# Two waits ahead of the loads of the second weight slab and of x's later chunks

## The chip, the cores and the metric

The kernel runs on one core of one Trainium2 chip. The metric is the device time of one execution in microseconds; the number quoted for a kernel is the median of several runs.

## What is computed

A trunk of two layers over 512 frames of width 1024, float32. Layer 0 mixes tokens by gated linear attention, layer 1 by chunked softmax attention with a learned position bias; each is followed by a SwiGLU channel mixer, and each of the four sub-layers ends in a layer norm of `alpha * x + sublayer(x)`. Cut to what matters here, the very start of layer 0:

```python
def reference(x, gla_w_in, ...):
    h = x
    for i in range(DEPTH):
        y = gla_mixer(h, ...) if i % 3 == 0 else rpa_mixer(h, ...)
        h = layer_norm(DEEPNORM_ALPHA * h + y, ln_g[i, 0], ln_b[i, 0])
        h = layer_norm(DEEPNORM_ALPHA * h + swiglu(h, ffn_w_in[i], ffn_w_out[i]), ln_g[i, 1], ln_b[i, 1])
    return h

def gla_mixer(x, w_in, ...):
    q, k, v, r, g_low = jnp.split(x @ w_in, [...], axis=-1)
    ...
```

The first thing computed is `v = x @ w_in[:, v columns]`, with 1024 rows of `w_in` to be summed over.

## The kernel before, in words

Each float32 product is made of three TensorE products in a reduced format. A weight or activation `a` is split into `hi`, its rounded copy, and `lo = a - hi`; the product is hi times hi, hi times lo and lo times hi. ScalarE makes most `hi` parts by copying, VectorE or GpSimd the `lo` parts by subtracting, and TensorE takes both.

The weights come as a stream of slabs of 128 x 1024 floats (512 KB), two to a pair. SyncE loads the pairs in order into two raw buffers (`raw`, L173), from which the splits are made into a ring of four (`w_hi`, `w_lo`). x arrives transposed in `x_t`, as eight chunks of 128 x 512 floats (256 KB each); its splits are `t_hi` and `t_lo`. In the first product one slab holds the weight rows that belong to two chunks of x: its first 512 columns belong to chunk 2k and its last 512 to chunk 2k + 1.

The start is laid out by hand so that TensorE can begin on a small piece. `FIRST` (L486) lists four transfers of 256 KB in order: the first half of slab 0, chunk 0 of x, the second half of slab 0, chunk 1 of x, each with a semaphore of its own, `first_full[0]` to `first_full[3]`:

```python
FIRST = [(True, 0, slice(0, HALF)), (False, 0, slice(0, SEQ)),
         (True, 1, slice(HALF, SLAB)), (False, 1, slice(0, SEQ))]
```

The work before and around the change, by engine, in the program's order:

- SyncE (L570 and on) issues the two halves of slab 0 (L578), then the whole of slab 1 (L579, 512 KB, semaphore `raw_full[0]`). It waits for `first_full[3]` (L580) and then issues the second pair, slabs 2 and 3 (L581, issued from L573, 1 MB), three small loads (L582 to L584), and the rest of the stream (L585 and on), each pair when its raw buffer is free.
- ScalarE (L612 and on; the part that matters begins at L868) issues chunks 0 and 1 of x (L870), then chunks 2 to 7 in three transfers of 512 KB (L872, semaphores `x_full`). Then it waits for each half of slab 0 and makes its `hi` part (L875, L876). The build puts the load of ScalarE's function table in front of the first of these. Then it splits slab 1 (L880, through `split_hi`, L638) and x's chunks 2 and 3 (L883), chunks 4 and 5, slab 2, chunks 6 and 7, slab 3.
- VectorE (L1738 to L1748) makes the `hi` of x's chunks 0 and 1 (L1741) as they land, the `lo` of each half of slab 0 (L1743) and of the two chunks (L1747), then the `lo` parts of slabs 1 to 3 (L1751) and of x's later chunks (L1759).
- TensorE runs five matmuls of zeros and one shorter one as a warm-up (L2277, L2278). It then takes the first slab half by half, in six rounds of four matmuls of 512 columns (L2088), each round waiting for its operand (L2098 to L2103). Slabs 1 and 2 follow in the same way, and from slab 3 on the products are made in threes (L2057 to L2059).

A row of the first four transfers, as it lies in one of the 128 partitions, is 512 floats (2 KB). A row of slab 1 is 1024 floats (4 KB), and so is a row of two chunks of x.

Of the kernel before, what the change touches and what calls it, by code (L numbers as in the profile page):

```python
# [104 lines left out]
def place_of(n):  # L105

    for b in (FFN_IN[0], FFN_IN[1]):
        if b <= n < b + TAIL:
            return n - TAIL
        if b - TAIL <= n < b:  # L110
            return n + TAIL
    return n


def down_layer(n):

    for f in range(DEPTH):
        if FFN_OUT[f] <= n < FFN_OUT[f] + DOWN:
            return f
    return None  # L120


def down_runs(first):

    runs = []
    for g in range(first, min(first + 4, BLOCKS)):
        if runs and runs[-1][0] == g // JF:
            runs[-1][2] += 1
        else:
            runs.append([g // JF, g % JF, 1, g - first])  # L130
    return runs
# [21 lines left out]
def build_program(nc, a):  # L153
    ctx = ExitStack()
    with ctx:
# [13 lines left out]
        def sem(name):  # L169
            return ctx.enter_context(nc.semaphore(name))  # L170
# [84 lines left out]
        def raw_pair(slot):  # L255

            return raw[:, slot, :, :] if slot < RAWS else more_raw[:, slot - RAWS, :, :]
# [3 lines left out]
        def operand_at(name, first, end, at):  # L261
            return first, end, sb_at(name, [P, end - first, SEQ // 2], F32R, region + at * KB)

        FIRST_PARTS = ((0, 4, 76, 80), (4, 6, 44, 46), (6, JF, 48, 71))
        op_his = [[operand_at(f"first_hi{i}", j0, j1, hi) for i, (j0, j1, hi, _) in enumerate(FIRST_PARTS)],
                  [operand_at("odd_hi", 0, JF, 53)], [operand_at("even_hi", 0, JF, 71)]]
        op_los = [[operand_at(f"first_lo{i}", j0, j1, lo) for i, (j0, j1, _, lo) in enumerate(FIRST_PARTS)],
                  [operand_at("odd_lo0", 0, 7, 64), operand_at("odd_lo1", 7, JF, 84)],
                  [operand_at("even_lo0", 0, 9, 44), operand_at("even_lo1", 9, JF, 82)]]
# [89 lines left out]
        first_full = [sem(f"first_full{i}") for i in range(4)]  # L359
# [198 lines left out]
        def weight_blocks(s):  # L558

            _, t, hd = unit(s)  # L560
            if hd == 0:
                return slice(t + 1, t + 1 + 5 * t + 1, 5)
            return slice(15 - 5 * t, 15 + t + 1, 6)
# [6 lines left out]
        @block.sync  # L570
        def _(sp):
            def load_pair(pair, slot):
                sp.dma_start(raw[:, slot, :, :], a["stream"][pair]).then_inc(raw_full[slot], 16)  # L573


            for i, (of_slab, j, cols) in enumerate(FIRST):
                if of_slab:
                    sp.dma_start(raw[:, 0, 0, cols], a["stream"][0][:, 0, cols]).then_inc(first_full[i], 16)  # L578
            sp.dma_start(raw[:, 0, 1, :], a["stream"][0][:, 1, :]).then_inc(raw_full[0], 16)  # L579
            sp.wait_ge(first_full[3], 16)  # L580
            load_pair(1, 1)  # L581
            sp.dma_start(wg_raw[:, :, :], a["w_gate_down"]).then_inc(small_full, 16)  # L582
            sp.dma_start(w_up[:, :], a["w_gate_up"]).then_inc(small_full, 16)
            sp.dma_start(b_gate[:, :], a["b_gate"]).then_inc(small_full, 16)  # L584
            for pair in range(RAWS, SLABS // 2):  # L585
                slot, n = SLOTS[pair], place_of(2 * pair)
                f = down_layer(n)
                if HELD[pair] is not None:
                    sp.wait_ge(hi_done, 2 * HELD[pair] + 2)
                    sp.wait_ge(lo_done, 2 * HELD[pair] + 2)  # L590
                if f is None:
                    sp.dma_start(raw_pair(slot), a["stream"][pair]).then_inc(raw_full[slot], 16)
                    continue
                for p, j, blocks, at in down_runs(2 * (n - FFN_OUT[f])):
                    if slot >= RAWS:
                        sp.wait_ge(slab_done, FFN_OUT[f])
                    if p in SUM_READY:
                        sp.wait_ge(summed[f], 16 * SUM_READY[p])
                    array, which = SOURCES[p]
                    sp.dma_start(raw_pair(slot).rearrange("p a c -> p (a c)")[:, at * HALF:(at + blocks) * HALF],  # L600
                                 a[array][f, which, :, j * HALF:(j + blocks) * HALF]).then_inc(raw_full[slot], 16)
            for t in range(TILES - 1):
                sp.wait_ge(normed[3], t + 1)
                sp.dma_start(a["out"][t * P:(t + 1) * P, :], h[:, t, :]).then_inc(out_full, 16)
            for half in range(2):
                sp.wait_ge(normed[3], TILES + half)
                cols = slice(half * HALF, (half + 1) * HALF)
                sp.dma_start(a["out"][(TILES - 1) * P:, cols], h[:, TILES - 1, cols]).then_inc(out_full, 16)
            sp.wait_ge(out_full, 16 * (TILES + 1))
# [3 lines left out]
        def _(act):  # L613
# [254 lines left out]
            for i, (of_slab, j, cols) in enumerate(FIRST):  # L868
                if not of_slab:
                    act.dma_start(x_t[:, j, cols], a["x_t"][:, j, cols]).then_inc(first_full[i], 16)  # L870
            for i in range(3):
                act.dma_start(x_t[:, 2 * i + 2:2 * i + 4, :], a["x_t"][:, 2 * i + 2:2 * i + 4, :]).then_inc(x_full[i], 16)  # L872
            for i, (of_slab, j, cols) in enumerate(FIRST):
# [1816 lines left out]
```

## Time and profile before

| | |
|---|---|
| median of 3 runs | 1132.55 us (1132.28 to 1132.69) |
| the profiled execution's own time | 1132.14 us |
| its span, first to last instruction | 1130.4 us |
| TensorE busy in the span | 1120.2 us, 99% |
| VectorE, ScalarE, GpSimd busy | 784.6, 569.8, 325.6 us |
| mean granted TensorE clock | 0.999 |

Times in a profile are microseconds from the span's start. The engines are PE (TensorE's matmuls), PEld (its weight loads), DVE (VectorE), ACT (ScalarE), POOL (GpSimd), SP (SyncE); a letter q behind a name is the engine's own queue of instructions, on which DMAs are issued. A line of the timeline gives the start, the duration, the engine, the line of the kernel, the operation with its output and inputs, how many instructions are merged into the line, and in brackets how long the engine stood idle before it and what released it. The ends of matmuls are modelled: neighbours overlap, and the distance between their starts is their pace.

### The profile page before, as it was taken

To read this page: it belongs to the slowest core of one execution; us is meant where nothing else is said; L and a number is where in the kernel's file an instruction comes from. 1 tells how busy PE (TensorE), PEld (TensorE's weight loads), DVE (VectorE), ACT (ScalarE), POOL (GpSimd) and SP (SyncE) were. 2 spreads that over 40 slices of the span, in tenths; PEclk is the share of its full clock that TensorE was granted. 3 is DMA by queue.
4 is the path that set the end of the run, shared out by engine and by line. 5 is a ranking of instruction groups with operands and counts; after the bars stand their busy time and mean duration, and the time that the engine had idled before them with its cause. 6 is when DMAs were issued, how large, how long until landed. Compare 5 with 4: busy or idle time off the path is not lost.

```text
span 1130.4 us, 18412 instructions
## 1 busy us (share of the span) xinstructions
PE 1120.2 (99%) x6828; PEld 994.7 (88%) x6828; DVE 784.6 (69%) x1263; ACT 569.8 (50%) x926; POOL 325.6 (29%) x215
## 2 busy tenths in 40 slices
PE   9999999999999999999999999999999999999997
PEld 7888888989999999888887787778989999998886
DVE  5070163798888885998604676766878888868987
ACT  4345144244555556555515565772445555556553
POOL 1538525142222112000445343551412222230001
PEclk9999999999999999999999999999999999999999
DMA  6433314076897764654332212132159879827551
GB/s 227 167 150 112 112 38 149 13 271 164 273 279 211 245 182 175 234 197 170 108 112 75 95 47 94 48 150 75 38 191 279 237 248 280 214 74 298 189 193 75
DMA packets 34459, 183.35 MB, mean 162 GB/s; under 512 B 3152, under 2 KB 7376, under 8 KB 20704
## 3 DMA queue, kind: packets, MB, share of 16 engines
q1 hardware_dynamic: 19472, 122.27, 30.1%
q0 software_dynamic: 8448, 46.14, 15.8%
q10 hardware_dynamic: 6480, 14.17, 3.5%
q8 instruction: 36, 0.59, 0.2%
q14 instruction: 23, 0.19, 0.0%
HBM read 180.46 MB, written 51.38 MB: 205 GB/s over the span
## 4 chain that ended last, share of the span: by engine, by line
PE 96%; DVE 1%; issue 1%; DMA 1%; ACT 0%; POOL 0%; SPq 0%; DVEq 0%; POOLq 0%; ACTq 0%
PE bank L2057 29%; PE bank L2059 29%; PE bank L2058 29%; PE bank L2509 2%; PE bank L2493 2%; PE bank L2140 1%; PE bank L2088 1%; PE bank L2530 1%; PE bank L2529 1%; DMA s_raw<-stream 1%; PE bank L2338 1%; DVE s_w_lo L1330 1%; PE bank L2331 0%; PE bank L2346 0%; PE bank L2324 0%
## 5 line engine op out<-in xcount | busy, mean ns | idle before, releaser
L2057 PE MATMUL bank<-s_t_hi,s_w_hi 128*128 128x256 f32 (+1 forms) x832 | 264.4, 318 | 0.0
L2058 PE MATMUL bank<-s_t_lo,s_w_hi 128*128 128x256 f32 (+1 forms) x832 | 262.8, 316 | 0.0
L2059 PE MATMUL bank<-s_t_hi,s_w_lo 128*128 128x256 f32 (+1 forms) x832 | 262.8, 316 | 0.0
L1179 POOL TENSOR_TENSOR s_w_lo<-s_raw,s_w_hi 128x1024 fp32r<-128x1024 f32 x64 | 160.1, 2512 | 180.3 <-ACT s_w_hi L638 180.3
L638 ACT ACTIVATE s_w_hi<-s_raw 128x1024 fp32r<-128x1024 f32 x107 | 111.3, 1057 | 114.6 <-PE bank L2059 90.5
L2059 PEld LDWEIGHTS bank<-s_t_hi,s_w_lo 128*128 128x128 f32 x832 | 158.6, 191 | 10.2
L2057 PEld LDWEIGHTS bank<-s_t_hi,s_w_hi 128*128 128x128 f32 x832 | 158.7, 191 | 9.7 <-issue 0.2
L2058 PEld LDWEIGHTS bank<-s_t_lo,s_w_hi 128*128 128x128 f32 x832 | 158.7, 191 | 9.4
L1216 POOL TENSOR_TENSOR s_w_lo<-s_raw,s_w_hi 128x512 fp32r<-128x512 f32 x36 | 67.2, 1866 | 274.3 <-ACT s_w_hi L768 274.3
L2057 PE MATMUL bank<-s_t_hi,s_w_s_hi 128*128 128x256 f32 x432 | 122.4, 283 | 0.0
L2059 PE MATMUL bank<-s_t_hi,s_w_s_lo 128*128 128x256 f32 x432 | 122.2, 283 | 0.0
L2058 PE MATMUL bank<-s_t_lo,s_w_s_hi 128*128 128x256 f32 x432 | 122.2, 283 | 0.0
L2057 PE MATMUL bank<-s_w_hi,s_t_hi 128*128 128x512 f32 x264 | 104.2, 395 | 0.0
L2059 PE MATMUL bank<-s_w_hi,s_t_lo 128*128 128x512 f32 x264 | 102.9, 390 | 0.0
L2058 PE MATMUL bank<-s_w_lo,s_t_hi 128*128 128x512 f32 x264 | 102.8, 389 | 0.0
L2057 PEld LDWEIGHTS bank<-s_t_hi,s_w_s_hi 128*128 128x128 f32 x432 | 82.9, 192 | 0.1
L2058 PEld LDWEIGHTS bank<-s_t_lo,s_w_s_hi 128*128 128x128 f32 x432 | 82.9, 192 | 0.0
L2059 PEld LDWEIGHTS bank<-s_t_hi,s_w_s_lo 128*128 128x128 f32 x432 | 82.9, 192 | 0.0
L1187 POOL TENSOR_SCALAR s_var_eps<-s_variance 128x1 f32<-128x1 f32 x15 | 4.9, 324 | 244.5 <-ACT s_squared L672 244.5
L1330 DVE TENSOR_TENSOR s_w_lo<-s_raw,s_w_hi 128x1024 fp32r<-128x1024 f32 x40 | 48.9, 1222 | 28.5 <-ACT s_w_hi L638 14.1
L2059 PEld LDWEIGHTS bank<-s_w_hi,s_t_lo 128*128 128x128 f32 x264 | 49.6, 188 | 10.5
L2057 PEld LDWEIGHTS bank<-s_w_hi,s_t_hi 128*128 128x128 f32 x264 | 49.6, 188 | 10.1 <-DVE s_t_lo L1336 0.2
(246 smaller groups left out, 2489.0 us busy)
## 6 DMA issues: line engine op xcount, KB each, us to landing
s_raw<-stream SPq DMA_DIRECT2D x75, 1024.0 KB, 4.8
sums<-down POOLq DMA_DIRECT2D x12, 2816.0 KB, 20.9
s_more_raw<-sums SPq DMA_DIRECT2D x12, 1024.0 KB, 4.9
sums<-sums POOLq DMA_DIRECT2D x4, 2816.0 KB, 12.9
s_raw<-down SPq DMA_DIRECT2D x8, 1024.0 KB, 4.9
s_ln_gb<-ln_gb ACTq DMA_DIRECT2D x4, 1024.0 KB, 7.0
s_more_raw<-down SPq DMA_DIRECT2D x4, 1024.0 KB, 7.5
s_raw<-sums SPq DMA_DIRECT2D x4, 1024.0 KB, 4.9
```

Of the source, the lines that this page charges most:

```text
L638: nc.scalar.activation(w_parts(n, cols)[0], raw_pair(SLOTS[pair])[:, n % 2, cols], ACT.Copy).then_inc(hi_done, new)
L1179: nc.gpsimd.tensor_tensor(lo, raw_pair(SLOTS[place // 2])[:, n % 2, cols], hi.bitcast(F32), ALU.subtract).then_inc(lo_done, new)
L1216: nc.gpsimd.tensor_tensor(w_lo[:, up_at, HALF:], raw[:, slot, 1, HALF:], w_hi[:, up_at, HALF:].bitcast(F32), ALU.subtract).then_inc(lo_don ...
L1330: nc.vector.tensor_tensor(lo, raw_pair(SLOTS[place // 2])[:, n % 2, cols], hi.bitcast(F32), ALU.subtract).then_inc(lo_done, new)
L2057: nc.tensor.matmul(out, l_hi, r_hi, start=start, stop=False, skip_group_check=skip)
L2058: nc.tensor.matmul(out, l_hi, r_lo, start=False, stop=False, skip_group_check=skip)
L2059: return nc.tensor.matmul(out, l_lo, r_hi, start=False, stop=stop, skip_group_check=skip)
L2088: last = nc.tensor.matmul(bank[bank_of(0, t)][:, :], x, w, start=(k == 0 and low_x + low_w == 0), stop=False)
L2140: last = nc.tensor.transpose(bank[banks[t][half]][:, k * P:(k + 1) * P], src[:, t, (4 * half + k) * P:(4 * half + k + 1) * P], ident[:, :])
L2338: last = nc.tensor.matmul(bank[GLA_O_BANKS[t][hd // 2]][:, (hd % 2) * GLA_DV:(hd % 2 + 1) * GLA_DV], g_am[:, t % 2, hd * P:(hd + 1) * P], ...
L2493: last = nc.tensor.matmul(bank[2 + hd][:, score_columns(t)], qk[q][rows, toks], qk[k][rows, keys], start=(i == 0), stop=(i == 2))
L2509: last = nc.tensor.transpose(bank[4 + hd][:, at:at + P], r_p[:, s % 4, j * P:(j + 1) * P], ident[:, :])
```

## The change

On SyncE two waits are put ahead of the issue of slab 1, and on ScalarE the same two ahead of the issues of x's chunks 2 to 7. Both engines go on when the first half of slab 0 and chunk 0 of x have landed. Nothing else is edited.

```diff
@@ -576,6 +576,8 @@
             for i, (of_slab, j, cols) in enumerate(FIRST):
                 if of_slab:
                     sp.dma_start(raw[:, 0, 0, cols], a["stream"][0][:, 0, cols]).then_inc(first_full[i], 16)
+            sp.wait_ge(first_full[0], 16)
+            sp.wait_ge(first_full[1], 16)
             sp.dma_start(raw[:, 0, 1, :], a["stream"][0][:, 1, :]).then_inc(raw_full[0], 16)
             sp.wait_ge(first_full[3], 16)
             load_pair(1, 1)
@@ -868,6 +870,8 @@
             for i, (of_slab, j, cols) in enumerate(FIRST):
                 if not of_slab:
                     act.dma_start(x_t[:, j, cols], a["x_t"][:, j, cols]).then_inc(first_full[i], 16)
+            act.wait_ge(first_full[0], 16)
+            act.wait_ge(first_full[1], 16)
             for i in range(3):
                 act.dma_start(x_t[:, 2 * i + 2:2 * i + 4, :], a["x_t"][:, 2 * i + 2:2 * i + 4, :]).then_inc(x_full[i], 16)
             for i, (of_slab, j, cols) in enumerate(FIRST):
```

## Rows read from the trace of the kernel before

**Rows 1.** The page: busy time, share of the span and instructions of each engine.

```profile
PE 1120.2 (99%) x6828; PEld 994.7 (88%) x6828; DVE 784.6 (69%) x1263; ACT 569.8 (50%) x926; POOL 325.6 (29%) x215
```

**Rows 2.** The chain of waits, 0 to 24 us: start, duration, what.

```profile
1.70 8.45 DMA s_raw<-stream
...
10.26 1.06 ACT s_w_hi L638
11.32 0.53 ACT s_t_hi L883
...
11.99 11.19 PE bank L2088 x48
```

**Rows 3.** The timeline, 0 to 12 us, all engines.

```profile
0.80 0.86 SPq L578 DMA_DIRECT2D s_raw<-stream  x2
...
1.70 0.43 SPq L579 DMA_DIRECT2D s_raw<-stream  x1
1.71 1.62 ACTq L872 DMA_DIRECT2D s_x_t<-x_t  x3
...
3.36 1.28 ACT L876 ACT_TABLE_LOAD   x1 [3.36 <-issue]
...
5.30 0.63 ACT L876 ACTIVATE s_w_hi<-s_raw 128x512 fp32r<-128x512 f32 x1 [0.66 <-DMA s_raw<-stream]
...
5.47 0.43 DVE L1741 CAST s_t_hi<-s_x_t 128x512 fp32r<-128x512 f32 x1 [3.47 <-DMA s_x_t<-x_t]
...
6.04 1.17 PE L2088 MATMUL bank<-s_w_hi,s_t_hi 128*128 128x512 f32 x4 [0.31 <-ACT s_w_hi L876]
...
7.71 0.33 SPq L573 DMA_DIRECT2D s_raw<-stream  x1
```

**Rows 4.** The DMA view, 0 to 6 us: packets by size.

```profile
DMA packets 468, 0.89 MB, mean 148 GB/s; under 512 B 35, under 2 KB 35, under 8 KB 468
```

**Rows 5.** DMA issues, whole span: count, KB each, median us to landing.

```profile
s_raw<-stream SPq DMA_DIRECT2D x75, 1024.0 KB, 4.8
...
s_more_raw<-sums SPq DMA_DIRECT2D x2, 256.0 KB, 2.6
```

**Rows 6.** The timeline of TensorE's groups of four matmuls around 11.99 us.

```profile
9.79 1.07 PE L2088 MATMUL bank<-s_w_lo,s_t_hi 128*128 128x512 f32 x4
...
10.70 1.07 PE L2088 MATMUL bank<-s_w_hi,s_t_lo 128*128 128x512 f32 x4
...
11.99 1.16 PE L2088 MATMUL bank<-s_w_hi,s_t_hi 128*128 128x512 f32 x4 [0.22 <-ACT s_t_hi L883]
...
12.98 1.07 PE L2088 MATMUL bank<-s_w_lo,s_t_hi 128*128 128x512 f32 x4
```

**Rows 7.** The timeline of ScalarE at 50 us: the first and last of three issues.

```profile
50.60 0.33 ACTq L895 DMA_DIRECT2D s_norm_g<-norm_g  x1
...
51.45 0.53 ACTq L653 DMA_DIRECT2D s_ln_gb<-ln_gb  x1
```

**Rows 8.** The timeline of TensorE's warm-up, from narrow windows, which start a new line each.

```profile
1.38 1.22 PE L2277 MATMUL bank<-s_g_am 128*128 128x256 f32 x2 [1.38 <-DVE s_g_am L1735]
...
2.81 1.49 PE L2277 MATMUL bank<-s_g_am 128*128 128x256 f32 x3
3.24 1.49 PE L2277 MATMUL bank<-s_g_am 128*128 128x256 f32 x3
...
4.92 0.59 PE L2277 MATMUL bank<-s_g_am 128*128 128x256 f32 x2
5.13 0.38 PE L2277 MATMUL bank<-s_g_am 128*128 128x256 f32 x1
```

**Rows 9.** Windows at the end, TensorE: stretch, length, busy (instructions), granted clock, DMA.

```profile
1123.00:1126.00 3.00, 0.16 (x1) 1.00 0.43 175
1126.00:1127.80 1.80, 0.00 (x0) 1.00 0.00 0
1127.80:1130.40 2.60, 0.00 (x0) 0.51 0.54 202
```

## The prediction

> **What bounds the kernel now.** I read the page first. TensorE is busy for 99% of the span [rows 1], so nearly every microsecond by which its real work starts later is a microsecond at the end, unless a later stall takes it up. So the question is when TensorE starts and where it stalls in the first 20 us, which is all that the change touches. The chain of waits for that stretch [rows 2] names the load of the second slab: issued at 1.70, it releases ScalarE at 10.26, which makes the slab's high part, then x's second block, and from 11.99 TensorE runs through. Read alone, this says that the second slab is late and that putting it later still would hurt. The timeline [rows 3] shows what lies ahead of it: TensorE already starts on the first half slab at 6.04, released by ScalarE's conversion at 5.30, which waited for the half slab's landing; VectorE's conversion of x's first chunk at 5.47 waited for that chunk. So two things matter: the start at 6.04, and the stall before 11.99. How large the stall is, TensorE's groups of four matmuls tell [rows 6]: 9.79 to 10.70 is 0.91 us, the pace without a stall; 10.70 to 12.98 is 2.28 us for two groups, against 1.82. The stall and its refill cost 0.46 us. Behind it there is almost nothing: of the 10.2 us in which TensorE is idle, 1.4 lie before the warm-up [rows 8], 7.2 after the last matmul at 1123.16 [rows 9] and 0.5 are named above, so about 1.1 us remain for the whole rest, and a shift at 12 us should reach the end.
>
> **The change, part by part.** The new waits let go when both first transfers have landed. VectorE starts on x's chunk at 5.47 at the landing of the later one [rows 3], so I call this moment T1 = 5.46.
>
> *Does T1 come earlier when the other loads are held back?* That is what the edit could gain. In the first 6 us the DMA engines moved 468 packets and 0.89 MB, 35 of them tiny [rows 4]. The other 433 at 2,048 bytes make 0.887 MB, the whole amount. The first four transfers (half slabs and single chunks of x) have rows of 2 KB; the second slab and x's later chunks have rows of 4 KB. So not one packet of what the change holds back had moved before 6 us, half a microsecond after T1. They stood in their queues behind the first four, which the change leaves as they are. I take T1 unchanged. Bounds: not later, since nothing is put ahead of them; at the earliest 0.80 plus 2.6, the time of a 256 KB load when little else runs [rows 5], so 3.4. The value nearest to the row is 5.46.
>
> By the Trainium skill's page "DMA: Bandwidth & Descriptors" (Anatomy of one DMA) a transfer takes some 2.0 us plus its bytes over 436 GB/s; the two loads together (0.52 MB) would land at about 4.0 by that estimate, and the sum below would be +1.1 instead of +2.5. The trace does not agree: the two had the queues' heads to themselves and landed at 5.3 and 5.46 [rows 3].
>
> *SyncE.* The second slab's issue moves from 1.70 to 5.46 and ends at 5.89 (0.43 as before). Behind it stands the wait for x's second chunk, after which the second pair was issued at 7.71 [rows 3]; that chunk's transfer is untouched, so the pair and the three small loads behind it keep their times. Cost on this queue: nothing, covered by the 1.8 us up to 7.71.
>
> *ScalarE.* Here is the cost. Three issues of x's later chunks took 1.62 us, from 1.71 to 3.33, and the table load of 1.28 us followed at once, at 3.36 [rows 3]. Both lay in the time before the landing, at no cost. They stand, in the program's order, between the new waits and the first conversion, so they now come after T1. Three issues: 1.62 as here, or 1.38 as later from 50.60 to 51.98 [rows 7]; three at that group's shortest, 0.33, would be 1.0, the lower bound. I take 1.5. The first conversion then starts at 5.46 + 1.5 + 0.03 + 1.28 + 0.02 = 8.29 instead of 5.30: **+2.99 us**. TensorE follows 0.74 behind as before (5.30 to 6.04), at 9.03. VectorE's low parts hang on the same conversion and move with it; the second half slab and second chunk have landed by 7.71 and wait for nothing.
>
> *What of it is given back.* TensorE's work on the first slab took 6.04 to 11.61 (10.70 + 0.91). It would now end at 14.60, and the second slab's parts must be there by then. The held-back loads are issued at 5.46 to 7.0, while the DMA engines are still busy with the second half slab and chunk until about 7.7 [rows 3], so they hardly run dry and the slab lands near 10.2 as before. At the latest it takes its old 8.45 us [rows 2] from 5.46: landed at 13.9, converted (1.06 and 0.53) by 15.6, a stall of about 1.0 in place of the old 0.38 before 11.99. At best there is no stall, as where 1 MB from the same stream lands in 4.8 us [rows 5]: 10.3, and ScalarE, whose two half conversions end at about 9.5, has the second slab and x's block ready by 12, with 2.6 us to spare. The old transfer's 8.45 us were mostly spent queued behind the first four, so I take the near end: the stall goes, **-0.46 us**. x's last chunks and the second pair caused no stall before; they arrive when they did, and are needed 2.5 us later.
>
> The sum is 2.99 - 0.46 = **+2.5 us**. The profiled execution took 1132.14 us (its span of 1130.4 and 1.7 around it), so it would take 1134.7; it lies 0.41 below the median of 1132.55, on which the same +2.5 gives **1135.1 us**. A measurement of this kernel can tell about 0.2%, 2.27 us, from no change: the forecast lies just beyond that.
>
> **The rivals.**
>
> *A, TensorE's clock falls in the longer gap (slower, more than forecast).* The warm-up matmuls start 0.43 us apart at 2.81 and 3.24 and 0.21 apart at 4.92 and 5.13 [rows 8]: the engine ran at 1.2 GHz and rose to 2.4 at about 4.9, after 3.5 us of busy time from 1.38 [rows 8]. (The granted clock's column reads 1.00 there and does not show it.) The change stretches the idle time after the warm-up, 0.31 us before 6.04 [rows 3], from 5.73 to 9.03: 3.3 us. At the end of the trace the last matmul ends at 1123.16; the granted clock is still 1.00 up to 1127.8, and falls to 0.51 over the last stretch [rows 9], so 4.6 us of idleness were bridged once. That speaks against a fall within 3.3. If it falls, the 3.5 us at half pace come again and cost half of that, 1.75: +4.3 us, **1136.8**.
>
> The skill's page "TensorE: Matmul & The Clock Gate" (section "HAM oscillation") warns that idle gaps between bursts of matmuls send the engine back to the lower clock; by that rule this rival would decide. The trace shows the fall at its end, only after the longer idle stretch.
>
> *B, the first two loads land sooner with nothing behind them (not slower).* Every 0.1 us that T1 gains comes off the sum; below T1 = 5.2 the result is within 0.2%. For it: in these 6 us the engines moved 148 GB/s [rows 4], while 1 MB of the same stream later lands in 4.8 us [rows 5], 218 GB/s with all its latency; something at the start is slow, and a shorter queue might help. Against it: rows 4. With T1 at 4.6 the sum is +1.7, **1134.2**; at its bound of 3.4 it is +0.5. It never becomes a gain that could be measured: for -2.27 the loads would have to land at 0.7, before their issue.
>
> *C, the table load does not wait behind the issues.* If it ran before T1, the first conversion would start 0.16 + 1.5 later than at 5.30, and without the stall +1.2 would remain, **1133.8**. Against it: it started when the last issue ended, not sooner, though ScalarE had been idle until then [rows 3].
>
> **How the numbers follow.** The forecast has 0.62, A 0.15, B 0.15, C 0.06; 0.02 is left for a gain by something that no row shows. Of the forecast's own 0.62, 0.07 lies below 2.27 us (issues as short as their lower bound: +2.0). So slower is 0.55 + 0.15 = 0.70, same 0.07 + 0.15 + 0.06 = 0.28, faster 0.02. The range reaches from 1133.9 (B down to T1 of about 4.3) to 1137.0 (A, with 0.2 for the median's spread); it leaves out C, the rest of B, and a late second slab together with A.
>
> **What would show it.** Right: ScalarE's first half-slab conversion near 8.3, preceded without a gap by three issues and a table load that begin at T1; TensorE's first real matmul near 9.0; its groups of four 0.91 apart with no break where 11.99 was; the rest of the trace shifted by 2.5 us. T1 well below 5.4 would show B. Matmuls of 512 columns 0.43 apart after 9.0 would show A. A table load before T1 would show C. A stall of TensorE near 14.6 would show that the second slab is late. The prediction is wrong outright if the first real matmul starts before 8.0 or the shift is taken up somewhere behind 20 us.

## The result, and the profile after

The changed kernel takes **1136.12 us** (median of 7 runs, 1135.89 to 1137.52) against 1132.38 for the kernel before (7 runs, 1131.97 to 1132.69): 3.7 us more, a ratio of 1.0034 (95% interval 1.0024 to 1.0045). The profiled execution took 1136.16 us, with a span of 1134.3; the one of before took 1132.14.

The chain of waits of the changed kernel, 0 to 30 us (start, duration, what), has ScalarE where the second slab's load stood [rows 2]:

```profile
0.79 4.40 DMA s_x_t<-x_t
...
5.27 0.36 ACTq L876
...
5.66 0.46 ACTq L876
...
6.15 0.45 ACTq L876
...
6.63 1.28 ACT L880
...
7.92 0.64 ACT s_w_hi L880
...
8.61 18.24 PE bank L2092 x72
```

The wait ends at 5.2, three issues follow, then the table load, then the first conversion. TensorE starts its real work at 8.61 instead of 6.04. From there its own instructions are the chain: the link from the slab's load, through ScalarE, to 11.99 is gone. (The changed kernel's lines stand 2 lines lower on SyncE and 4 lower behind ScalarE's waits: L880 is the old L876, L2092 the old L2088.)

The timeline of TensorE, 5 to 18 us, in groups of four matmuls (start, duration of the group, line, form), is to be read by the distance of the starts, as in [rows 6]:

```profile
5.81 0.60 PE L2282 MATMUL bank<-s_g_am 128*128 128x128 f32 x2
8.61 1.21 PE L2092 MATMUL bank<-s_w_hi,s_t_hi 128*128 128x512 f32 x4 [2.20 <-ACT s_w_hi L880]
9.64 1.89 PE L2092 MATMUL bank<-s_w_lo,s_t_hi 128*128 128x512 f32 x4
11.33 1.89 PE L2092 MATMUL bank<-s_w_hi,s_t_lo 128*128 128x512 f32 x4
13.03 1.11 PE L2092 MATMUL bank<-s_w_hi,s_t_hi 128*128 128x512 f32 x4
13.98 1.08 PE L2092 MATMUL bank<-s_w_lo,s_t_hi 128*128 128x512 f32 x4
14.90 1.07 PE L2092 MATMUL bank<-s_w_hi,s_t_lo 128*128 128x512 f32 x4
15.81 1.07 PE L2092 MATMUL bank<-s_w_hi,s_t_hi 128*128 128x512 f32 x4
```

Two groups take 1.69 and 1.70 us where the pace is 0.91: they ran at about half clock. The windows of TensorE (stretch, length, busy with instructions, granted clock, DMA) show it outright:

```profile
6.24:9.65 3.41, 1.21 (x6) 1.00 0.85 214
9.65:13.06 3.41, 3.41 (x10) 0.50 1.01 406
13.06:20.00 6.94, 6.94 (x32) 1.00 0.81 313
```

The granted clock was 0.50, 1.2 GHz, from 9.65 to 13.06, and 2.4 GHz again behind it. The engine had stood idle for 2.20 us before 8.61, and the fall came only 1.0 us after it had begun to work again. Ahead of the gap it had hardly been at full clock: in this execution the last warm-up matmul of 256 columns took 0.63 us, where the trace of before has 0.38 [rows 8].

```profile
5.38 0.63 PE L2281 MATMUL bank<-s_g_am 128*128 128x256 f32 x1
```

So the profiled execution's account is: start, 8.61 - 6.04 = +2.57. Five steps from the first group to the sixth cost 14.90 - 8.61 = 6.29 us, against 10.70 - 6.04 = 4.66 before: +1.63 by the half clock. Behind the sixth group the break of [rows 6] is gone: 14.90 to 15.81 is 0.91, and the 0.46 are given back. Together +3.7, the difference of the medians. (The two profiled executions differ by 4.0; the other 0.3 lie outside this stretch.)

### The profile page after: what moved, and what is told of

Same layout as the page of the kernel before. It is cut to its first block, busy times and chain, and to the rows that moved or that the text cites. A ratio compares the mean times of both kernels' runs of the same rounds, so it can differ in the third digit from the quotient of the medians.

```text
span 1134.3 us, 18414 instructions
## 1 busy us (share of the span) xinstructions
PE 1122.3 (99%) x6828; PEld 996.3 (88%) x6828; DVE 784.8 (69%) x1263; ACT 569.9 (50%) x926; POOL 325.7 (29%) x215
## 4 chain that ended last, share of the span: by engine, by line
PE 94%; issue 2%; DVE 2%; DMA 1%; ACT 1%; ACTq 0%; POOL 0%; DVEq 0%; POOLq 0%; SPq 0%
PE bank L2061 28%; PE bank L2062 28%; PE bank L2063 28%; PE bank L2513 2%; PE bank L2497 2%; PE bank L2092 2%; PE bank L2144 1%; DVE s_w_lo L1334 1%; PE bank L2534 1%; PE bank L2533 1%; DMA s_more_raw<-down 1%; PE bank L2342 1%; PE bank L2335 0%; PE bank L2350 0%; DMA s_x_t<-x_t 0%
```

## The experiments

The medians stand beside those of the kernel before from the same batch (1132.28 for the first four runs, 1132.39 for the next three, 1132.24 for the last).

**Only SyncE waits.** The changed kernel without ScalarE's two waits:

```diff
-            act.wait_ge(first_full[0], 16)
-            act.wait_ge(first_full[1], 16)
```

> Only SyncE waits; ScalarE issues and loads its table as before the change. Theory (the cost is ScalarE's issues and table load moved behind the landing, plus the clock fall that the longer gap brings): TensorE's first real matmul within 0.3 us of 6.0, no clock fall after it, and a time within 0.6 us of the kernel before, about 1132.4. Rival (the second slab, issued later, arrives late): it landed at 11.07 in the changed kernel against 10.15; if its arrival sets the time, the stall ahead of the second slab grows by about 0.9 us and the time is about 1133.3.

Measured: 1134.55 us, ratio 1.0023 (1.0014 to 1.0032). The theory falls on this side: this wait costs 2.3 us by itself. TensorE started at 6.11, as expected; its first group took 1.15 us (6.11 to 7.26) instead of 1.01, the following ones 0.91, full pace. The loss is a stall ahead of the second slab, as in the rival, but larger than the rival had it. The timeline of this run:

```profile
5.59 0.33 SPq L581 DMA_DIRECT2D s_raw<-stream  x1
...
10.90 1.07 PE L2090 MATMUL bank<-s_w_hi,s_t_lo 128*128 128x512 f32 x4
...
12.56 1.06 ACT L640 ACTIVATE s_w_hi<-s_raw 128x1024 fp32r<-128x1024 f32 x1 [4.70 <-DMA s_raw<-stream]
...
14.28 1.17 PE L2090 MATMUL bank<-s_w_hi,s_t_hi 128*128 128x512 f32 x4 [2.31 <-ACT s_t_hi L885]
15.28 1.08 PE L2090 MATMUL bank<-s_w_lo,s_t_hi 128*128 128x512 f32 x4
```

The slab, issued at 5.59, landed just before ScalarE's conversion at 12.56, and TensorE stood idle for 2.31 us. The windows of this run show the DMA engines full meanwhile (the last two figures are their mean busy share and GB/s):

```profile
6.30:9.60 3.30, 3.30 (x16) 1.00 1.03 389
9.60:13.00 3.40, 2.36 (x11) 1.00 1.05 434
```

With the engines full, what was issued late was moved late: x's six chunks, issued from 1.7 on the other queue, had their turn first. From 6.5 to 9.5 us ScalarE's queue (q10) moved 1.12 MB and SyncE's (q1), on which the slab stood, 0.05 (packets, MB, share of the engines):

```profile
q10 hardware_dynamic: 318, 1.12, 98.9%
q1 hardware_dynamic: 17, 0.05, 4.1%
```

The clock held across the 2.31 us of idle time in this profile: 14.28 to 15.28 is the full pace of a first group. Three of the eleven executions took 1135.75 to 1136.06 us at a mean granted clock of 0.997, the other eight 1134.23 to 1134.58 at 0.998 or 0.999. It may be that the clock fell in those three; no trace shows it.

**Only ScalarE waits.** The changed kernel without SyncE's two waits:

```diff
-            sp.wait_ge(first_full[0], 16)
-            sp.wait_ge(first_full[1], 16)
```

> Only ScalarE waits; the second slab is issued at 1.7 as before the change. Theory: the whole loss is here, first real matmul near 8.6, half clock for some 3.4 us after it, 1135.8 to 1136.4. Rival (SyncE's late issue carries part of it): 1135 or less, with the first real matmul clearly before 8.4.

Measured: 1136.01 us, ratio 1.0035 (1.0021 to 1.0049). As the theory had it: first real matmul at 8.82, and half clock again in the window from 9.6 to 13.0:

```profile
6.30:9.60 3.30, 0.81 (x4) 0.98 1.04 390
9.60:13.00 3.40, 3.40 (x9) 0.51 1.03 408
```

This median is the middle of five executions that lie far apart, from 1134.37 (mean granted clock 0.999) to 1137.34, so its tenths say little; the profiled one is the median itself.

ScalarE's waits alone cost 3.7 us, SyncE's alone 2.3, and both together 3.7. They do not add: a slab that comes late is not missed by a TensorE that starts late.

**The table load ahead of the wait.** The changed kernel with a copy of one column in front of ScalarE's waits:

```diff
+            act.wait_ge(am_zeroed, 1)
+            nc.scalar.activation(variance[:, 0:1], g_am[:, 0, 0:1], ACT.Copy)
             act.wait_ge(first_full[0], 16)
             act.wait_ge(first_full[1], 16)
```

> The changed kernel with a copy of one column ahead of ScalarE's waits, so that the table load of 1.28 us runs before the landing. Theory: first conversion at the landing (5.2) plus the issues (1.33), TensorE at about 7.3, no stall ahead of the second slab; if the clock holds over the shorter gap 1133.2, if it falls 1134.9. Rival (the table load is not on the path): first real matmul stays at 8.6 and the time at 1136.1.

Measured: 1133.39 us, ratio 1.0013 (1.0004 to 1.0022). One copy gives back 2.7 us of the 3.7 (2.6 when each median is taken against its own batch). The timeline, ScalarE and then TensorE:

```profile
1.71 1.28 ACT L874 ACT_TABLE_LOAD   x1 [1.71 <-PEq L2688]
...
5.28 1.33 ACTq L878 DMA_DIRECT2D s_x_t<-x_t  x3
6.65 1.15 ACT L882 ACTIVATE s_w_hi<-s_raw 128x512 fp32r<-128x512 f32 x2 [3.44 <-issue]
...
7.33 1.20 PE L2094 MATMUL bank<-s_w_hi,s_t_hi 128*128 128x512 f32 x4 [1.44 <-ACT s_w_hi L882]
8.37 1.07 PE L2094 MATMUL bank<-s_w_lo,s_t_hi 128*128 128x512 f32 x4
9.28 1.07 PE L2094 MATMUL bank<-s_w_hi,s_t_lo 128*128 128x512 f32 x4
```

The load moves to 1.71 and the start to 7.33, 1.28 sooner than in the changed kernel; the idle time is 1.44 us instead of 2.20, and the clock holds (9.28 - 8.37 = 0.91). The theory had no stall ahead of the second slab; a small one is there, as the groups start at 12.00, 13.09 and 14.09, 0.27 us more than the pace. Two of the eleven executions took 1134.93 and 1135.15 us, near the 1134.9 that was expected for a fallen clock; their mean granted clocks, 0.998 and 0.999, do not settle it.

**A longer warm-up.** The changed kernel with

```diff
-WARM = 5
+WARM = 10
```

> The changed kernel with ten instead of five warm-up matmuls, so that TensorE is busy for most of the gap. Theory (1.6 us of the loss is the half clock after the gap): full clock from the first real matmul at 8.6 on, time about 1134.4, 1.7 below the changed kernel. Rival (the clock is lost for another reason, or costs nothing at the end): half clock again or full clock with the time still at 1136.1.

Measured: 1134.41 us, ratio 1.0020 (1.0011 to 1.0029), to the tenth what was expected. TensorE starts no sooner, at 8.67 by its timeline, but from a gap of 0.88 us and at full clock:

```profile
8.67 1.19 PE L2092 MATMUL bank<-s_w_hi,s_t_hi 128*128 128x512 f32 x4 [0.88 <-ACT s_w_hi L880]
9.70 1.08 PE L2092 MATMUL bank<-s_w_lo,s_t_hi 128*128 128x512 f32 x4
10.62 1.07 PE L2092 MATMUL bank<-s_w_hi,s_t_lo 128*128 128x512 f32 x4
```

1136.12 - 1134.41 = 1.7 us (1.6 when each median is taken against its own batch) is the half clock's share in the medians, beside the 1.63 read from the profile. What remains, 2.1 us, is the late start less the old stall.

**Holding back without a blocked ScalarE.** Both queues hold the same loads, but ScalarE issues its three behind its first conversion:

```diff
-            act.wait_ge(first_full[0], 16)
-            act.wait_ge(first_full[1], 16)
-            for i in range(3):
-                act.dma_start(x_t[:, 2 * i + 2:2 * i + 4, :], ...).then_inc(x_full[i], 16)
             for i, (of_slab, j, cols) in enumerate(FIRST):
                 if of_slab:
                     act.wait_ge(first_full[i], 16)
                     nc.scalar.activation(w_hi[:, 0, cols], raw[:, 0, 0, cols], ACT.Copy).then_inc(first_hi, 1)
+                    if j == 0:
+                        act.wait_ge(first_full[1], 16)
+                        for k in range(3):
+                            act.dma_start(x_t[:, 2 * k + 2:2 * k + 4, :], ...).then_inc(x_full[k], 16)
```

> Both queues hold the same loads back until the first pair has landed, but ScalarE issues its three behind its first conversion, with the table loaded before. This is the holding back by itself, without a blocked ScalarE. Theory (in the changed kernel the late second slab is only covered by the late start): TensorE starts near 6.0, and the second slab and x's second block, landing near 11.1 to 11.5 as in the changed kernel, leave a stall of 0.8 to 1.5 us where it was 0.38; 1133.0 to 1133.8. Rival (holding back frees the engines for what is needed first and would pay if ScalarE were not blocked): 1132.3 or less.

Measured: 1133.37 us, ratio 1.0009 (1.0000 to 1.0018). The median lies in the theory's range, though the interval reaches down to no change. TensorE started at 6.09, and the stall is 1.05 us where it was 0.22 [rows 6], by the timeline's bracket:

```profile
5.49 0.43 DVE L1745 CAST s_t_hi<-s_x_t 128x512 fp32r<-128x512 f32 x1 [3.48 <-DMA s_x_t<-x_t]
...
6.09 1.83 PE L2092 MATMUL bank<-s_w_hi,s_t_hi 128*128 128x512 f32 x4
7.76 1.08 PE L2092 MATMUL bank<-s_w_lo,s_t_hi 128*128 128x512 f32 x4
...
13.55 1.16 PE L2092 MATMUL bank<-s_w_hi,s_t_hi 128*128 128x512 f32 x4 [1.05 <-ACT s_t_hi L887]
```

Not all of this profile's loss is the slab's. From the sixth group to the eighth it took 3.12 us (11.43 to 14.55) against 2.28 before, 0.84 more; but the first group took 1.67 us (6.09 to 7.76) against 1.01, at half pace, because the clock had not yet risen at the end of the warm-up. That is another 0.66, and the profiled execution (1133.69) lies 0.3 above the median.

The first of the lines answers a second question. Nothing but the first four transfers was issued until then, and x's first chunk still landed only just before 5.49, as in the kernel before at 5.47 [rows 3]. In this execution holding back gained nothing for the start of TensorE.

**The first pair alone.** The changed kernel with the waits moved up between the first and the second of the first transfers on each queue, so that the second half slab and x's second chunk are held back too:

```diff
                 if of_slab:
                     sp.dma_start(raw[:, 0, 0, cols], ...).then_inc(first_full[i], 16)
-            sp.wait_ge(first_full[0], 16)
-            sp.wait_ge(first_full[1], 16)
+                    if j == 0:
+                        sp.wait_ge(first_full[0], 16)
+                        sp.wait_ge(first_full[1], 16)
```

and the same on ScalarE.

> The changed kernel with the second half slab and x's second chunk held back as well, so that the first two loads have the DMA engines to themselves. It measures how early they can land. Theory (they had their queues' heads before, and what is slow is the start itself): not before 4.8, against 5.46 in the kernel before and 5.2 in the changed one. Rival (sharing made them slow): 4.2 or sooner. The second half then lands late, so the time is not of use.

Measured in one execution (1135.61 us): VectorE's conversion started at 4.75.

```profile
4.75 0.43 DVE L1747 CAST s_t_hi<-s_x_t 128x512 fp32r<-128x512 f32 x1 [2.74 <-DMA s_x_t<-x_t]
```

A little sooner than the theory's 4.8, far from the rival's 4.2. Against this the first two landed some 0.5 us later with the second pair behind them (5.2, changed kernel) and 0.7 later with everything behind them (5.46, before), each in one execution; 3.9 of the 4.7 us from issue to landing are there without any other load in flight. The clock fell in this run too, here before the real work began at 8.72, after 3.05 us of idle time:

```profile
4.80:8.10 3.30, 0.88 (x5) 1.00 0.54 143
8.20:11.50 3.30, 2.78 (x7) 0.50 0.97 372
```

**The second slab by halves.** The kernel before, without the change; the second slab and x's chunks 2 and 3 are loaded and split in halves, as the first slab is. The core of the edit, on ScalarE (VectorE and TensorE follow suit, SyncE loads the two halves):

```diff
-                if i == 0:
-                    split_hi(1)
+            act.wait_ge(out_full, 16)
+            nc.scalar.activation(w_hi[:, 1, 0:HALF], raw[:, 0, 1, 0:HALF], ACT.Copy).then_inc(first_hi, 1)
+            act.wait_ge(rows_full, 16)
+            nc.scalar.activation(t_hi[:, 2:3, :], x_t[:, 2:3, :], ACT.Copy).then_inc(x_hi, 1)
...
```

> The kernel before, without the change, with the second slab and x's chunks 2 and 3 loaded and split in halves as the first slab is, so that TensorE needs only half of them at 11.6. Theory (the 0.46 us stall ahead of the second slab comes from the landing of the whole): no break between the groups of four around 11.6, time 0.3 to 0.5 below the kernel before. Rival (ScalarE's added pieces or the fourth issue delay the first conversion): a start later than 6.1 and no gain.

Measured: 1132.12 us, ratio 0.9999 (0.9990 to 1.0008). The break is gone from the timeline, 11.07 to 11.98 to 12.89:

```profile
6.25 1.34 PE L2103 MATMUL bank<-s_w_hi,s_t_hi 128*128 128x512 f32 x4
7.44 1.08 PE L2103 MATMUL bank<-s_w_lo,s_t_hi 128*128 128x512 f32 x4
...
11.07 1.07 PE L2103 MATMUL bank<-s_w_hi,s_t_lo 128*128 128x512 f32 x4
...
11.98 1.07 PE L2103 MATMUL bank<-s_w_hi,s_t_hi 128*128 128x512 f32 x4
...
12.89 1.07 PE L2103 MATMUL bank<-s_w_lo,s_t_hi 128*128 128x512 f32 x4
```

but the rival took part: the fourth issue delayed the table load and so the start, by 0.2 us. Another 0.18 went in the first group, which took 1.19 us (6.25 to 7.44) against 1.01, as the clock rose late. The median is 0.27 us lower, and with an interval of 1 us to either side no gain can be told.

**The same with late issues.** As the last run, with x's chunks 4 to 7 issued behind the first conversion:

```diff
-            for i in range(1, 3):
-                act.dma_start(x_t[:, 2 * i + 2:2 * i + 4, :], ...).then_inc(x_full[i], 16)
...
                     nc.scalar.activation(w_hi[:, 0, cols], raw[:, 0, 0, cols], ACT.Copy).then_inc(first_hi, 1)
+                    if j == 0:
+                        for k in range(1, 3):
+                            act.dma_start(x_t[:, 2 * k + 2:2 * k + 4, :], ...).then_inc(x_full[k], 16)
```

> As the run with the second slab by halves, but ScalarE issues x's chunks 4 to 7 behind its first conversion, so that the table load ends before the landing again. Theory (the 0.2 us by which that run started later came from the fourth issue and the table load behind it): first real matmul at 6.0 to 6.1, no break around 11.6, 0.4 to 0.6 below the kernel before, 1131.8 to 1132.0. Rival (the later issue of chunks 4 to 7 makes them late): a stall of TensorE behind 17 us and a time at or above the kernel before.

Measured: 1132.37 us, ratio 1.0000 (0.9991 to 1.0009): inconclusive. In its profile there is no stall behind 6.23, so the rival falls, but x's first chunk landed late in that execution and the start was 6.23 again. Whether either version is 0.3 us better than the kernel before stays open; the spread of the first landings is as large as that.

## Why the prediction was right, and where it was off

The direction, the place and most of the size were right, and the measured time lies in the range, between the forecast of 1135.1 and rival A's 1136.8. What happened is the forecast's mechanism with rival A on top; the range held it because its upper end was A's price, and a start that came sooner than forecast made up for a part of A. Point by point:

- **T1 unchanged.** Right within 0.25 us, but not for its reason. T1 was 5.2 to 5.3 in the changed kernel and in two runs built on it, 5.49 in the run that held the same loads back without blocking ScalarE, and 5.37 to 5.66 in the five profiles in which fewer loads or none were held back. A gain of some 0.25 us is likely, and not shown. The step took it that loads which stand in their queues, with no packet moved, take nothing from those in front. The first lines of the DMA view, 0 to 5.2 us, of the kernel before and of the changed one, speak against that:

```profile
DMA packets 357, 0.67 MB, mean 128 GB/s; under 512 B 32, under 2 KB 32, under 8 KB 357
DMA packets 446, 0.84 MB, mean 161 GB/s; under 512 B 37, under 2 KB 37, under 8 KB 446
```

The engines moved 0.84 to 0.86 MB by then in all four profiles that hold the loads back on both queues behind the first four, and 0.63 to 0.70 in the five others. The effect is shown, its cause is not. The estimate of a landing at about 4.0 went by a formula that the Trainium skill's page "DMA: Bandwidth & Descriptors" (Anatomy of one DMA) gives for transfers issued by GpSimd; these were issued by SyncE and ScalarE, and even alone they landed at 4.72.

- **ScalarE: three issues and the table load behind the wait, +2.99.** Right, and shown by the run with the early table. The size was 2.57: T1 0.25 sooner, and the issues took 1.33 us, not 1.5.
- **The stall of 0.46 given back.** Right: 14.90 to 15.81.
- **SyncE costs nothing, and the second slab lands near 10.2 as before.** Wrong in its grounds. The slab landed at about 11.1 (ScalarE's conversion at 11.18, which waited for it), and in the run with SyncE's waits alone it cost 2.3 us. The step counted what stands behind the wait on SyncE's queue and took it that the DMA engines hardly run dry and serve the slab at its old place. Where SyncE alone waits, x's chunks took that place. Where both wait, the engines did run low: x's second chunk landed by 6.50 instead of 7.71, so that the second pair, too, was issued sooner, and the loads issued from 5.27 on were slow to start. The lines of the changed kernel, and then the windows from 5.5 to 9.5 us of the kernel before and of the changed one:

```profile
6.50 0.33 SPq L573 DMA_DIRECT2D s_raw<-stream  x1
...
11.18 1.06 ACT L640 ACTIVATE s_w_hi<-s_raw 128x1024 fp32r<-128x1024 f32 x1 [2.10 <-DMA s_raw<-stream]
...
5.50:9.50 4.00, 3.69 (x18) 1.00 1.00 383
...
5.50:9.50 4.00, 1.80 (x8) 1.00 0.77 198
```

The engines moved 198 GB/s where it had been 383; the run that holds the loads back without blocking ScalarE has 198 as well. In the sum it did no harm only because ScalarE's delay covers it, as the bound of 13.9 had allowed.

- **Rival A, the clock.** This is the step that failed. It got 0.15, because 4.6 us of idleness had been bridged at the end of the trace [rows 9]. One stretch bridged is no bound for another: here the clock fell behind a gap of 2.2 us, after work had resumed. It measured 1.63 us where the rival's price was 1.75. The Trainium skill's page "TensorE: Matmul & The Clock Gate" (section "HAM oscillation") warns that idle gaps between bursts of matmuls lead back to the lower clock. The trace of the changed kernel agrees: the granted clock was 0.50 from 9.65 to 13.06. The profile with SyncE's waits alone does not, as 2.31 us of idle time passed there without a fall.
- **Rival B** took part with 0.25 us at most, the sooner T1.
- **Rival C** falls: the table load ran at 6.63, behind the issues.

Forecast and outcome differ by 1.0 us: the clock adds 1.6, the sooner start takes off 0.4, and the median of before is 0.2 lower than the one that the forecast was added to.

## What to carry to other kernels

A wait on an engine's queue delays everything behind it in program order: here three DMA issues and a table load that had filled idle time before the landing. Before holding loads back, look whether they take anything from what they are held back for (here some 0.25 us for the first two, and that not surely), and whether the DMA engines stay busy while they wait. Where a change lengthens TensorE's idle time after its warm-up, the warm-up should grow with it: a fall of the clock can be a second bill, here 1.6 us, and an earlier table load or a longer warm-up avoided it in the profiles.

## What the runs showed that was not expected

- The clock fell after 2.20, 2.49 and 3.05 us of idle time behind the warm-up, and held in the profiles with 1.44 and 0.88 us. It also held across the 2.31 us of the run with SyncE's waits alone, and for 4.6 us at the end of the trace of before [rows 9]. Idle time alone does not tell when it falls.
- The same warm-up does not bring the clock up at the same time in every execution. It rose at about 4.9 us in the trace of before [rows 8], and in the run that holds the loads back without blocking ScalarE so late that the first group of real work, begun at 6.09, still ran at half pace.
- Loads that only stand in their queues slow those in front of them: with them held back, x's second chunk landed by 6.50 instead of 7.71. TensorE had no use for that here.
- The two waits' costs overlap almost wholly: 2.3 and 3.7 us alone, 3.7 together.
- What holds the first loads up is mostly the start itself: 256 KB on each queue, with nothing else in flight, landed 3.9 us after issue (4.72 by VectorE's start at 4.75), and a 256 KB load later in the kernel takes 2.6 [rows 5].
